# One store for each column half of the output, from two queues, and three constant products around the memory output product

**Profiler page.** How to read it: one execution, slowest core, us unless ns; L and a number is a source line. 1 busy time by engine, 2 the same in 40 slices (tenths; PEclk the granted TensorE clock), 3 DMA queues, 4 the chain that set the end, 5 groups by cost and what they waited for, 6 DMA issues and landing times.

```text
span 221.5 us, 4380 instructions; the slowest of 8 cores (219.3 to 221.5 us)
## 1 busy us (share of the span) xinstructions
PE 209.9 (95%) x1382; PEld 144.5 (65%) x1382; DVE 88.5 (40%) x163; ACT 77.6 (35%) x157; POOL 39.0 (18%) x61
## 2 busy tenths in 40 slices
PE   6599999999999999999999999999999999999980
PEld 2499987866886788866499777775333334466860
DVE  2589945674682835546356263212101001010101
ACT  2768633644664554326335222221030110400001
POOL 7699902410041500010100201000000000000000
PEclk9889999999999999999999999999999999999996
DMA  4999999999999999362999999999999999999401
GB/s 94 281 288 306 310 331 338 336 348 324 311 334 324 325 317 304 119 209 81 347 317 312 292 335 325 353 334 305 310 300 336 319 351 340 338 311 337 169 0 47
DMA packets 20821, 62.90 MB, mean 284 GB/s; under 512 B 2496, under 2 KB 4928, under 8 KB 20800
## 3 DMA queue, kind: packets, MB, share of 16 engines
q1 hardware_dynamic: 20624, 62.11, 86.8%
q0 software_dynamic: 176, 0.52, 0.8%
HBM read 62.36 MB, written 0.26 MB: 283 GB/s over the span
## 4 chain that ended last, share of the span: by engine, by line
PE 92%; DMA 2%; ACT 1%; issue 1%; DVE 1%; SPq 0%; DVEq 0%; ACTq 0%
PE bank L1285 37%; PE bank L1277 15%; PE bank L1279 14%; PE bank L1278 14%; PE bank L1292 5%; DMA first_nat<-in_w 2%; PE bank L1511 2%; PE bank L1482 2%; PE bank L1570 1%; PE bank L1477 1%; PE bank L1299 1%; PE bank L1554 0%; PE bank L1389 0%; PE bank L1456 0%; ACT mv L835 0%
## 5 line engine op out<-in xcount | busy, mean ns | idle before, releaser
L996 DVE SCALAR_TENSOR_TENSOR w_halves<-w_raw,gains,w_halves 128x512 fp32r<-128x512 f32 (+2 forms) x37 | 27.4, 757 | 20.0 <-ACT w_halves L768 19.7
L768 ACT ACTIVATE w_halves<-w_raw,gains 128x512 fp32r<-128x512 f32 (+2 forms) x37 | 22.9, 634 | 11.8 <-PE bank L1279 11.7
L1277 PE MATMUL bank<-w_halves,xt 128*128 128x296 f32 (+1 forms) x64 | 23.1, 361 | 2.4 <-DVE w_halves L996 2.4
L1278 PE MATMUL bank<-w_halves,xt 128*128 128x296 f32 (+1 forms) x64 | 22.7, 355 | 0.0
L1279 PE MATMUL bank<-w_halves,xt 128*128 128x296 f32 (+1 forms) x64 | 22.6, 354 | 0.0
L653 POOL TENSOR_TENSOR stat<-stat,neg_half 128x1 f32<-128x1 f32 (+3 forms) x8 | 5.8, 720 | 89.8 <-DVE stat L1241 36.4
L1277 PEld LDWEIGHTS bank<-w_halves,xt 128*128 128x128 f32 x64 | 12.7, 198 | 4.7 <-issue 3.3
L1116 DVE SCALAR_TENSOR_TENSOR hidden<-bank,stat,silu 128x512 f32<-128x512 f32 (+1 forms) x3 | 2.1, 706 | 33.7 <-PE bank L1285 33.7
L1285 PE MATMUL bank<-w_raw,h_t 128*64 128x512 f32 (+1 forms) x64 | 14.2, 574 | 0.0
L1278 PEld LDWEIGHTS bank<-w_halves,xt 128*128 128x128 f32 x64 | 12.7, 199 | 1.4
L1279 PEld LDWEIGHTS bank<-w_halves,xt 128*128 128x128 f32 x64 | 12.7, 199 | 1.3
(11 more groups left out here) (281 smaller groups left out, 406.9 us busy)
## 6 DMA issues: line engine op xcount, KB each, us to landing
w_raw<-in_w SPq DMA_DIRECT2D x49, 512.0 KB, 16.1
late_x<-in_w SPq DMA_DIRECT2D x19, 512.0 KB, 9.2
w_raw<-in_w SPq DMA_DIRECT2D x10, 384.0 KB, 12.9
x_raw<-in_xt SPq DMA_DIRECT2D x8, 256.0 KB, 6.5
late_km<-in_w SPq DMA_DIRECT2D x4, 512.0 KB, 12.1
late_vm<-in_w SPq DMA_DIRECT2D x4, 512.0 KB, 13.8
first_x_raw<-in_w SPq DMA_DIRECT2D x3, 512.0 KB, 17.4
late_mem<-in_w SPq DMA_DIRECT2D x3, 512.0 KB, 11.0
```

The lines of the kernel that those rows point to most:

```text
L768: act.activation(halves(n)[0], raw(n), ACT.Copy, scale=gains[:, g:g + 1]).then_inc(w_hi, 1)
L996: dve.scalar_tensor_tensor(lo, raw(n), gains[:, g:g + 1], hi.bitcast(F32), ALU.mult, ALU.subtract).then_inc(w_lo, 1)
L1277: pe.matmul(dst, lhs[0], rhs[0], start=first, stop=False, skip_group_check=True)
L1278: pe.matmul(dst, lhs[0], rhs[1], start=False, stop=False, skip_group_check=True)
```

**Starting point.**

- time, median of 3: 225.81 us (222.41 to 243.72)
- the profiled execution: 223.06 us, its longest span 221.5 us (core 0)
- spans of the 8 cores: 219.3 to 221.5 us
- PE (TensorE) busy: 209.9 us, 95%
- PEld (weight load) busy: 144.5 us, 65%
- DVE busy: 88.5 us, 40%
- ACT busy: 77.6 us, 35%
- chain that ended last: PE 92%, DMA 2%, ACT 1%, issue 1%, DVE 1%
- granted clock, core 0, 145 to 155 us: 1.00
- granted clock, core 0, 216 to 222 us: 0.60

**Task.**

```python
h = x
h = h + hybrid_mixer(rmsnorm(h, mix_g), ...)         # MLA and forgetting attention, 8 heads each
h = h + memory_cross_attention(rmsnorm(h, memq_g), mem, ...)
h = h + (silu(xn @ w_gate) * (xn @ w_up)) @ w_down   # xn = rmsnorm(h, ffn_g), D_FF = 2816
return rmsnorm(h, final_g)

def memory_cross_attention(xn, mem, mem_g, w_mq, w_mkv, w_mo):   # 4 heads of 128, 256 memory tokens
    q = xn @ w_mq
    k, v = split(rmsnorm(mem, mem_g) @ w_mkv)
    p = softmax(q @ k.T * 128 ** -0.5)
    return (p @ v) @ w_mo
```

**Change tried.** In the list of steps three "idle" steps are added: one behind the last piece of the product `mv`, one inside MPV between the memory's two token halves, and one behind MPV. Each claims a bank and multiplies zeros with zeros, 128 rows and 512 columns in bfloat16; no engine reads the result. At the end each column half is stored by one DMA that covers both sides (128 rows of 256 columns) instead of two (64 rows each). ACT issues the store of the half that it scales, from its own queue, and SyncE the store of DVE's half.

```diff
-STEPS += gemm("mv", 2, 3) + [("mqT",)] + gemm("mv", 3, 4) + [("MS",)] + gemm("mv", 4, 7) + [("MPT",)] + gemm("mv", 7) + take("mv")
-STEPS += [("MPV",)] + gemm("mo0") + take("mo0") + ...
+STEPS += gemm("mv", 2, 3) + [("mqT",)] + gemm("mv", 3, 4) + [("MS",)] + gemm("mv", 4, 7) + [("MPT",)] + gemm("mv", 7) + [("idle", 0)] + take("mv")
+STEPS += [("MPV",), ("idle", 1)] + gemm("mo0") + take("mo0") + ...
...
     if kind == "MPV":
-        return [((*step, h), ("DVE" if h else "ACT",)) for h in range(2)]
+        return [((*step, h), ("DVE" if h else "ACT",)) for h in range(2)] + [(("idle", 2), ())]
+    if kind == "idle":
+        return [(step, ())]
...
+        def stores(half):
+            c = half * 256
+            dst = out.rearrange("n (s m) -> s n m", s=SIDES)[:, :, c:c + 256]
+            return dst, out_rows[:, c:c + 256]
...
-            for half in (1, 0):
-                sp.wait_ge(out_made[half], 1)
-                for s in range(SIDES):
-                    c = half * 256
-                    sp.dma_start(out[:, s * HALF + c:s * HALF + c + 256],
-                                 out_rows[s * OWN:(s + 1) * OWN, c:c + 256]).then_inc(stored, 16)
-            sp.wait_ge(stored, 64)
+            sp.wait_ge(out_made[1], 1)
+            sp.dma_start(*stores(1)).then_inc(stored, 16)
+            sp.wait_ge(stored, 32)
...
                     act.activation(out_rows[:, 0:256], out_rows[:, 0:256], ACT.Copy, scale=st(H_RSTD + LAST)).then_inc(out_made[0], 1)
+                    act.wait_ge(out_made[0], 1)
+                    act.dma_start(*stores(0)).then_inc(stored, 16)
...
+            def constant(key):
+                pe.matmul(claim(key)[:, :], zeros_bf[:, 0:P], zeros_bf[:, :], start=True, stop=True,
+                          skip_group_check=True).then_inc(full(key), 1)
...
                             if m == NM - 1:
                                 mm.then_inc(full(("MPV", h)), 1)
+                        if m == 0:
+                            constant(("idle", 2))
+                elif kind == "idle":
+                    constant(step)
```

More of the change, by code:

```diff
@@ L105 @@
 STEPS += gemm("mv", 1, 2) + take("mq")
-STEPS += gemm("mv", 2, 3) + [("mqT",)] + gemm("mv", 3, 4) + [("MS",)] + gemm("mv", 4, 7) + [("MPT",)] + gemm("mv", 7) + take("mv")
-STEPS += [("MPV",)] + gemm("mo0") + take("mo0") + gemm("mo1", 0, 3) + [("hT", 1, 0)] + gemm("mo1", 3) + take("mo1")
+STEPS += gemm("mv", 2, 3) + [("mqT",)] + gemm("mv", 3, 4) + [("MS",)] + gemm("mv", 4, 7) + [("MPT",)] + gemm("mv", 7) + [("idle", 0)] + take("mv")
+STEPS += [("MPV",), ("idle", 1)] + gemm("mo0") + take("mo0") + gemm("mo1", 0, 3) + [("hT", 1, 0)] + gemm("mo1", 3) + take("mo1")
 STEPS += gemm("gate0", 0, 3) + [("hT", 1, 1)] + gemm("gate0", 3, 4)
```

**Outcome.** Run time went up by 1.7%.

| | before | changed |
|---|---|---|
| time, median | 223.04 us (6 runs, 222.16 to 243.72) | 226.77 us (6 runs, 226.27 to 226.99) |
| ratio of the times, 95% interval | | 1.017 (1.0139 to 1.0201) |
| spans of the 8 cores, profiled execution | 219.3 to 221.5 us | 223.7 to 225.0 us |
| first store issued, mean of the 8 cores | 215.88 us | 216.11 us |
| from that issue to the end of the span, mean of the 8 cores | 4.18 us | 8.22 us |

The account below looks back on a forecast made before the run. The prediction took TensorE (busy 95% of the span) to bound the middle and the stores alone the end. Stores -1.6 us and constants +0.3 us gave -1.3 us: 221.4 us, range 219.8 to 224.2.

Parts of the forecast that it names:

- That the end of the kernel is nothing but the stores, so that all of a change there counts: End of the kernel, last two output halves: nothing overlaps, only stores are left, all on the path setting the end.
- That a merged store lands about 2.0 us after its issue, or at worst with its issue twice as long: Final stores: doubled store lands at 219.3, 1.9 us earlier, or 1.3 us earlier if its issue doubles; taken as -1.6.
- That issuing from two queues saves time: Final stores: both halves issued at once at about 217.3 instead of four in a row on SyncE; within the -1.6 us.
- That the constants add 0.3 us: Three constant products on TensorE: first and third cost 0 to 0.1 each, the middle nearly 0.24; together +0.3 us.
- The middle constant: Constant between the memory's token halves: hardly a wait there, mv ready at 148.12, first half through at 148.2; costs nearly 0.24 us.
- That the constants could win nothing, as the granted clock was 1.00 there: Stretch of the three constants: granted clock already 1.00 throughout, so no clock for them to win.
- The way to the other side that was named, a store as long as the two that it replaces: 128-row store gains nothing at the end, constants and shifted bank order put 0.7 us or more on TensorE's path: 223.5 us.

**Why the prediction was wrong.**

The forecast was 221.4 us, 1.3 us faster; measured were 226.77 us against 223.04, 1.7% slower, outside the range of 219.8 to 224.2 us. The main cause is the merging of the stores. Each merged store is worked off by 2 DMA engines instead of 16, and both by the same two, so that the end of the kernel, from the first store's issue to the end of the span, takes 8.22 us instead of 4.18 (means of the 8 cores). With the merging alone added to the kernel before, the end took 8.03 us and the kernel 227.12 us; with the merging alone taken out of the changed kernel, 3.26 us and 221.65 us (the kernel before took 223.34 and 223.09 us beside them).

- **That the end of the kernel is nothing but the stores, so that all of a change there counts: right.** The span of the middle core (the median of the 8) rose by 3.9 us (220.30 to 224.22), the end by 4.04 us.
- **That a merged store lands about 2.0 us after its issue, or at worst with its issue twice as long: this is the step that failed.** It gave the stores -1.6 us in the sum, and they cost +4.04. The 2.0 us had been measured on stores of 64 rows with one stride, and they were carried over to one of 2 x 64 rows. The issue grew little on SyncE (0.67 us against 0.56) and by more on ScalarE's queue (1.14 to 1.38 us), but it is the moving that decides: in core 0 SyncE waited 7.6 us for the landing, against 1.5 before. The profile shows why. In the kernel before the four stores leave 64 packets under 512 B, 16 a store; in the changed one the two stores leave 4, 2 a store. In core 0 the rate stays at 48 GB/s where it had reached 181, although the packets took no more engine time in all (14.2 us, 17.5 before). The Trainium skill, page "DMA: Bandwidth & Descriptors", section "Why a DMA increments its semaphore by 16 and not by 1", states that a DMA is split over the largest number of engines, up to 16, that divides the slowest dimension of both its sides, and, for queues of SyncE and ScalarE, over the lowest-numbered ones. By that rule the old stores (64 rows on both sides) get 16 engines and the merged ones (2 sides at the destination, 128 partitions at the source) get 2, always the same pair. The traces agree on both counts: 2 small packets a store, and an end of 5.70 us, about halfway between 3.26 and 8.22, when only one of the two halves was stored merged. No run gave a store another outer dimension than 2 or 64; that it is this dimension that sets the number, and not another trait of the merged form, is the page's rule and not shown here.
- **That issuing from two queues saves time: right.** It had no price of its own, only the -1.6 us together with the merging. Alone, with a store for each side, the second queue took the end from 4.18 to 3.23 us, -0.95 us: two issues then stand in a row instead of four, and the last landing still follows.
- **That the constants add 0.3 us: wrong.** From the first product with the probabilities to the first of the output projection it was 2.50 us before and 2.49 us after. The middle constant had been denied a wait because the profile draws the 16 products as one busy piece of 2.21 us, and half of that was taken for the first half's time. Those ends are modelled. The first half is through after 0.91 us, where the constant starts in the changed kernel; the second half started 1.14 us after the first, with the constant in between or not. In the kernel before TensorE's weight loader pauses 0.17 us there (the profile names no releaser), and loads on at 148.24 us, 0.12 us after VectorE's share of the values is ready at 148.12.
- **That the constants could win nothing, as the granted clock was 1.00 there: the times speak against it, and the cause is open.** With the constants alone the kernel took 222.68 us against 223.34, ratio 0.9946 (0.9911 to 0.9981), although no stage around them is shorter. Most of the gain is in the slowest core. In kernels without the constants (the one before, the merging alone, the second queue alone) one core was over 2 us behind the execution's median core in 19 of 50 executions; in kernels with them (the changed one and three variants of it) in 1 of 34. Without the executions with a late core the medians are 222.68 and 222.86 us. What holds such a core up was caught in no trace: the mean granted clock of late cores was from 0.965 to 0.995. The traces that there are even make it hard to see how the constants could matter. In all seven the granted clock of every core is 1.00 from 20 to 212 us, and cores that are behind are so long before the constants: in the kernel before core 0 is 1.82 us behind core 4 at the first cast to `upto` (35.71 against 33.89 us), 1.84 us at the first product with the probabilities and 1.93 us at the first store. Part of such a lag goes with a lower granted clock at the start (0.95 and 0.88 in the first two stretches of 10 us in core 0, 1.00 in core 4), part does not: with the merging alone core 5 was 2.07 us behind core 7 at that cast, both at 1.00. The cores over 2 us behind the median, of which there is no trace, may differ in this. Late cores also explain why the second queue alone gave 223.38 us and no gain: its middle core was 0.95 us faster, but 4 of its 9 executions had a late core.
- **The way to the other side that was named, a store as long as the two that it replaces, had the right place and a far too small size** (223.5 us): it had the end gain nothing and took 0.7 us from the constants, and did not count how many engines carry the bytes.

**What to carry to other kernels.**

Before stores are merged, look at the outermost dimension of both sides of the transfer: with an outer dimension of 2 at the destination 2 of 16 DMA engines were at work, and 256 KB took 8.2 us to go out instead of 4.2. (No load was tried.) Four stores of 64 plain rows from two queues were the best form here, an end of 3.26 us, although they cost more issues. The number of packets under 512 B in the DMA view went with the number of engines here: 16 for each plain store, 2 for each merged one, 34 for two plain and one merged. It is worth a look whenever a landing is longer than its bytes explain, and so is the rate. And half of a busy piece that the profile draws over many products is no measure of when the first half is through; the weight loads and their pauses tell more.

**What the runs showed of the hardware.**

- A second queue gave no DMA engines of its own: two merged stores from two queues ended 8.22 us after the first issue, from one queue 8.03 us. The Trainium skill, page "DMA: Bandwidth & Descriptors", section "Issuing engines are not separate DMA queues", says that DMAs run on the same 16 engines whichever engine starts them, and the traces agree.
- One DMA engine moved about 24 GB/s of 1 KB packets to the output, an estimate from 48 GB/s with two at work: one packet in about 43 ns.
- The issue of a merged store took 0.67 us on SyncE, but 1.14 us (cores 1, 3, 5, 7) or 1.37 to 1.38 us (cores 0, 2, 4, 6) on ScalarE's queue, and the end went with it: 7.9 us in the odd cores and 8.5 to 8.6 us in the even ones. With both merged stores issued by SyncE it was 8.0 to 8.1 us in all cores. Why the end differs by more than the issue is open.
- Three products that nobody reads cost no time inside waits of 0.2 to 0.3 us (2.49 to 2.54 us from the first product with the probabilities to the output projection, with them and without). A core over 2 us late was seen in 1 of 34 executions with them and in 19 of 50 without, the cause open.
